# Expert numbers looked up by row and column of the candidates' staircase, four heads at a time, in place of a one-hot over 50 candidates a head

### Which function is being tuned?

```python
v1, i1 = lax.top_k(s1, 16)                       # best 16 of 128 row keys
v2, i2 = lax.top_k(s2, 16)                       # best 16 of 128 column keys
cand = v1[..., :, None] + v2[..., None, :]       # 16 x 16 sums
cidx = i1[..., :, None] * 128 + i2[..., None, :]
sc, j = lax.top_k(cand, 16)                      # best 16 of the sums
e = jnp.take_along_axis(cidx, j, axis=-1)        # the experts' numbers
g = jax.nn.softmax(sc, axis=-1)
a = gelu(einsum('nhkd,nd->nhk', pu[e], h))       # 128 rows of 4 KB a token
out = einsum('nhk,nhkd->nd', g * a, pv[e])       # and 128 more
```

### Which lines change?

A look-up's part now takes four heads, so a tile has two parts where it had eight. The position of a winner in the staircase is compared with the 16 starts of the staircase's rows, and the steps between the rows' numbers are summed, which gives the row key's number and the start of the row packed in one float; a few small operations take them apart; the column is position less start, and a one-hot over 16 columns gives the column key's number. The 50 candidates' expert numbers (`cidx`) are no longer formed. `fi` has a tile of its own, `taf` lies in it. The first tile's gathers wait for a part of four heads where they waited for one head. The plan's weight of a part changes, so the work beside the gathers is spaced anew.

```diff
+WHOLE = 1.5 * 2.0 ** 23
+LP = 2
+HPL = PH // LP
...
-    return [("pick", t, part) for part in range(PH + 2)] + [("e", t)]
+    return [("pick", t, part) for part in range(LP + 2)] + [("e", t)]
...
-        return 0.2, {"pick": 3.0 if 0 < s[-1] <= PH else 8.0, ...
+        return 0.2, {"pick": 7.5 if 0 < s[-1] <= LP else 7.0, ...
...
-                    if t == 0 and k % PK == 0:
-                        pool.wait_ge(head_picked, k // PK + 1)
+                    if t == 0 and k % (HPL * PK) == 0:
+                        pool.wait_ge(head_picked, k // (HPL * PK) + 1)
...
-                    link.add(dve.tensor_scalar(i1[:, :, 0, :], i1[:, :, 0, :], float(NKEYS), None, ALU.mult))
-                    link.wait()
-                    for src, dst in ((vv, cand), (i1, cidx)):
-                        for i, m, n, o in stair_runs():
...
+                    for i, m, n, o in stair_runs():
...
+                    link.add(dve.scalar_tensor_tensor(ff[:, :, 0, :], ff[:, :, 0, :], 64.0 * NKEYS,
+                                                      stairs[0:R, :].unsqueeze(1).to_broadcast([R, PH, PK]), ALU.mult, ALU.add))
                     link.wait()
                     top16(lambda x: top[0:R, x, :], lambda x: tat[0:R, x, :], lambda x: cand[0:R, x, :], PH)
+                    link.add(dve.tensor_copy(steps1[0:R, :, 0:1], ff[:, :, 0, 0:1]))
+                    link.add(dve.tensor_tensor(steps1[0:R, :, 1:PK], ff[:, :, 0, 1:PK], ff[:, :, 0, 0:PK - 1], ALU.subtract))
+                    link.wait()
                     link.add(dve.tensor_copy(taf[0:R], tat[0:R]))
...
                 def look_up(t, part):
-                    R, hh = ROWS[t], part - 1
-                    c = PH * t + hh
+                    R, c = ROWS[t], LP * t + part - 1
+                    hs = slice((part - 1) * HPL, part * HPL)
+                    four = [R, HPL, PK, PK]
+                    at, e = taf[0:R, hs, :], ef[0:R, hs, :]
...
-                    dve.tensor_tensor(hot[0:R], iota[0:R, :].unsqueeze(1).to_broadcast([R, PK, NCAND]),
-                                      taf[0:R, hh, :].unsqueeze(2).to_broadcast([R, PK, NCAND]), ALU.is_equal).then_inc(hot_step, 1)
-                    dve.wait_ge(hot_step, c * 2 + 1)
-                    dve.tensor_tensor(hot[0:R], hot[0:R], cidx[0:R, hh:hh + 1, :].to_broadcast([R, PK, NCAND]), ALU.mult).then_inc(hot_step, 1)
-                    dve.wait_ge(hot_step, c * 2 + 2)
-                    dve.tensor_reduce(ef[0:R, hh, :], hot[0:R], AX.X, ALU.add).then_inc(hot_done, 1)
+                    link.wait()
+                    link.add(dve.tensor_tensor(hot[0:R], at.unsqueeze(3).to_broadcast(four),
+                                               stairs[0:R, :].unsqueeze(1).unsqueeze(1).to_broadcast(four), ALU.is_ge))
+                    link.wait()
+                    link.add(dve.tensor_tensor(hot[0:R], hot[0:R], steps1[0:R, hs, :].unsqueeze(2).to_broadcast(four), ALU.mult))
+                    link.wait()
+                    link.add(dve.tensor_reduce(e, hot[0:R], AX.X, ALU.add))
+                    link.wait()
+
+                    link.add(dve.tensor_scalar(row2[0:R], e, 31.5, 1.0 / 64.0, ALU.subtract, ALU.mult))
+                    for op in (ALU.add, ALU.subtract):
+                        link.wait()
+                        link.add(dve.tensor_scalar(row2[0:R], row2[0:R], WHOLE, None, op))
+                    link.wait()
+                    link.add(dve.scalar_tensor_tensor(col[0:R], row2[0:R], 64.0, e, ALU.mult, ALU.subtract))
+                    link.wait()
+                    link.add(dve.tensor_copy(e, row2[0:R]))
+                    link.add(dve.tensor_tensor(col[0:R], at, col[0:R], ALU.add))
+                    link.wait()
+                    link.add(dve.tensor_tensor(hot[0:R], col[0:R].unsqueeze(3).to_broadcast(four),
+                                               iota[0:R, 0:PK].unsqueeze(1).unsqueeze(1).to_broadcast(four), ALU.is_equal))
+                    link.wait()
+                    i2 = fi[0:R].rearrange("p (h two) k -> p h two k", two=2)[:, hs, 1, :]
+                    link.add(dve.tensor_tensor(hot[0:R], hot[0:R], i2.unsqueeze(2).to_broadcast(four), ALU.mult))
+                    link.wait()
+                    link.add(dve.tensor_reduce(row2[0:R], hot[0:R], AX.X, ALU.add))
+                    link.wait()
+                    dve.tensor_tensor(e, e, row2[0:R], ALU.add).then_inc(hot_done, 1)
```

More of the change, by code:

```diff
@@ L281, in load_of @@
     if k in ("pick", "rd", "bias", "ln"):
-        return 0.2, {"pick": 3.0 if 0 < s[-1] <= PH else 8.0, "rd": 0.3 + 2.1 * LEN[s[1]] / 1024, "bias": 1.0, "ln": 6.5}[k]
+        return 0.2, {"pick": 7.5 if 0 < s[-1] <= LP else 7.0, "rd": 0.3 + 2.1 * LEN[s[1]] / 1024, "bias": 1.0, "ln": 6.5}[k]
     if k in ("kout", "fin", "ht", "c1", "c2", "c3", "tp", "vl", "lg", "ix"):
@@ L480, in streaming_step @@
             seen[0] += 1
-        elif s[0] == "pick" and s[2] == PH + 1:
+        elif s[0] == "pick" and s[2] == LP + 1:
             seen[1] += 1
@@ L545, in streaming_step @@
         eps = sb("eps", [P, 1])
-        iota = sb("iota_sb", [P, NCAND])
+        iota = sb("iota_sb", [P, PK])
         gain2, offset2 = sb("ln2_g_sb", [P, D]), sb("ln2_b_sb", [P, D])
@@ L589, in streaming_step @@
         iu = sb("key_at", [P, TMAX, 2 * PH, PK], U32)
-        cand, cidx = sb("cand", [P, PH, NCAND]), sb("cand_e", [P, PH, NCAND])
+        cand = sb("cand", [P, PH, NCAND])
+        fi, stairs = sb("key_at_f", [P, 2 * PH, PK]), sb("stairs", [P, PK])
         top, tat = sb("top", [P, PH, PK]), sb("top_at", [P, PH, PK], U32)
-        taf, ef = sb("top_at_f", [P, PH, PK]), sb("expert_f", [P, PH, PK])
-        hot = sb("one_hot", [P, PK, NCAND])
-        fi = hot[:].rearrange("p a b -> p (a b)")[:, 0:2 * PH * PK].rearrange("p (b k) -> p b k", k=PK)
+        taf, ef = fi[:].rearrange("p (h two) k -> p h two k", two=2)[:, :, 0, :], sb("expert_f", [P, PH, PK])
+        hot = sb("one_hot", [P, HPL, PK, PK])
+        spare = cand[:].rearrange("p a b -> p (a b)")
+        col, row2, steps1 = (spare[:, a:a + n * PK].rearrange("p (h k) -> p h k", k=PK)
+                             for a, n in ((PH * PK, HPL), (PH * PK + HPL * PK, HPL), (PH * PK + 2 * HPL * PK, PH)))
         tot = sb("total", [P, PH])
@@ L624, in streaming_step @@
         v_in = [sem(f"v_in{j}") for j in range(RV)]
-        (top_done, step, hot_step, hot_done, e_asked, e_given, picked, e_turned, e_copied, dot_done, gelu_done, w_done, w_turned, w_kept, w_set,
+        (top_done, step, hot_done, e_asked, e_given, picked, e_turned, e_copied, dot_done, gelu_done, w_done, w_turned, w_kept, w_set,
          v_used, acc_read, y_step, y_ready, y_out, root2_asked, root2_given, head_picked) = (sem(n) for n in (
-            "top_done", "pick_step", "hot_step", "hot_done", "exp_asked", "exp_given", "picked", "expert_turned", "expert_copied",
+            "top_done", "pick_step", "hot_done", "exp_asked", "exp_given", "picked", "expert_turned", "expert_copied",
             "dot_done", "gelu_done", "w_done", "w_turned", "w_kept", "w_set", "v_used", "acc_read", "y_step", "y_ready", "y_out",
@@ L691, in constants_in @@
                     for dst, src in ((ident[:], io["ident"]), (wfa[:], io["w_fa"]), (bfa[:], io["b_fa"]),
-                                     (mask[:], io["gla_mask"]), (reset[:], io["reset"][:, 0:NMAX]), (iota[:], io["iota"])):
+                                     (mask[:], io["gla_mask"]), (reset[:], io["reset"][:, 0:NMAX]), (iota[:], io["iota"][:, 0:PK])):
                         sp.dma_start(dst, src).then_inc(const_in, 16)
@@ L1624, in candidates @@
                     link.wait()
-                    i1 = fi[0:R].rearrange("p (h two) k -> p h two k", two=2)
+                    ff = fi[0:R].rearrange("p (h two) k -> p h two k", two=2)
                     vv = v[0:R, s].rearrange("p (h two) k -> p h two k", two=2)
-                    link.add(dve.tensor_scalar(i1[:, :, 0, :], i1[:, :, 0, :], float(NKEYS), None, ALU.mult))
-                    link.wait()
-                    for src, dst in ((vv, cand), (i1, cidx)):
-                        for i, m, n, o in stair_runs():
[L1631 to L1640, removed]
@@ new lines, in candidates @@
+                    for i, m, n, o in stair_runs():
+                        for x in range(m) if n > 1 else (0,):
+                            if n > 1:
+                                out = cand[0:R, :, o + x * n:o + (x + 1) * n]
+                                one = vv[:, :, 0, i + x:i + x + 1].to_broadcast([R, PH, n])
+                                two = vv[:, :, 1, 0:n]
+                            else:
+                                out = cand[0:R, :, o:o + m]
+                                one = vv[:, :, 0, i:i + m]
+                                two = vv[:, :, 1, 0:1].to_broadcast([R, PH, m])
+                            link.add(dve.tensor_tensor(out, one, two, ALU.add))
@@ L1647, in finish_pick @@
                     R = ROWS[t]
```

(10 more changed lines are left out.)

### What did one profiled run look like?

How to read it: one execution, slowest core, us unless ns; L and a number is a source line. 1 busy time by engine, 2 the same in 40 slices (tenths; PEclk the granted TensorE clock), 3 DMA queues, 4 the chain that set the end, 5 groups by cost and what they waited for, 6 DMA issues and landing times.

```text
span 4399.9 us, 37714 instructions
## 1 busy us (share of the span) xinstructions
PE 2682.6 (61%) x12614; PEld 1629.5 (37%) x12614; DVE 2563.9 (58%) x5983; ACT 502.4 (11%) x1153; POOL 2381.4 (54%) x2116
## 2 busy tenths in 40 slices
PE   8897075787637668876466667878762233232444
PEld 6686054466414334664233333446540000000000
DVE  2216979724595995326767998443678554554311
ACT  2301012300001112100002112210100000000000
POOL 0000544535565675445564766544766777777774
PEclk8698576689867776887777676679885556565666
DMA  4254587889989997799897998678997999999997
GB/s 100 61 160 113 195 246 230 302 282 322 329 301 304 339 352 270 266 311 328 301 319 261 346 358 291 232 273 290 354 354 283 357 375 375 364 363 358 389 374 289
DMA packets 661902, 1288.91 MB, mean 293 GB/s; under 512 B 94400, under 2 KB 387712, under 8 KB 661712
## 3 DMA queue, kind: packets, MB, share of 16 engines
q0 software_dynamic: 304128, 1107.43, 68.5%
q1 hardware_dynamic: 357584, 179.07, 14.6%
HBM read 1280.13 MB, written 6.20 MB: 292 GB/s over the span
## 4 chain that ended last, share of the span: by engine, by line
PE 33%; DVE 23%; DMA 20%; POOL 14%; issue 8%; ACT 2%; SPq 1%; DVEq 0%; POOLq 0%; ACTq 0%
PE ring L814 13%; POOL v_rows L787 8%; DVE u_rows L1711 7%; PE acc L1050 7%; DMA v_rows<-in_pv,expert_by_token 6%; POOL u_rows L777 5%; DMA w_blocks<-in_pkT 5%; PE ring L950 4%; DMA w_blocks<-in_w_in 3%; PE ring L820 3%; DVE stage L1525 3%; DVE m L1523 3%; DMA w_blocks<-in_w_pb 2%; PE turns L970 2%; DMA u_rows<-in_pu,expert 2%
## 5 line engine op out<-in xcount | busy, mean ns | idle before, releaser
L777 POOL DMA_INDIRECT u_rows<-in_pu,expert x1056 | 1223.6, 1159 | 1634.1 <-DVE dots L1711 911.8
L1711 DVE CUSTOM_DVE_ANT_0 u_rows<-u_rows,h 128x1024 f32<-128x1024 f32 x1056 | 1265.5, 1220 | 541.1 <-DMA u_rows<-in_pu,expert 525.3
L1050 PE MATMUL acc<-v_rows,columns 128*32 128x512 f32 x4224 | 796.8, 891 | 932.4 <-DMA v_rows<-in_pv,expert_by_token 931.5
L787 POOL DMA_INDIRECT v_rows<-in_pv,expert_by_token x1056 | 1157.5, 1096 | 365.4 <-issue 298.4
L814 PE MATMUL ring<-xT_sb,w_blocks 128*128 128x256 f32 (+1 forms) x3296 | 869.1, 424 | 194.7 <-DMA w_blocks<-in_pkT 105.4
L814 PEld LDWEIGHTS ring<-xT_sb,w_blocks 128*128 128x128 f32 x3296 | 683.7, 211 | 381.1 <-issue 163.2
L1050 PEld LDWEIGHTS acc<-v_rows,columns 128*32 128x32 f32 x4224 | 158.8, 141 | 1426.8 <-issue 1418.6
L1570 DVE TENSOR_TENSOR stage<-stage,ring 128x256 f32<-128x256 f32 (+1 forms) x64 | 27.4, 429 | 347.6 <-PE ring L814 347.6
L1523 DVE MAX8 m<-stage 128x8 f32<-128x384 f32 (+6 forms) x209 | 182.8, 874 | 1.3
L1525 DVE MATCH_REPLACE8 stage<-m,stage 128x384 f32<-128x384 f32 (+6 forms) x209 | 180.0, 861 | 0.0
L1545 DVE CUSTOM_DVE_ANT_0 stage<-ring,stage 128x128 f32<-128x128 f32 (+8 forms) x72 | 54.2, 753 | 205.2 <-PE ring L950 139.1
(11 more groups left out here) (198 smaller groups left out, 2558.3 us busy)
## 6 DMA issues: line engine op xcount, KB each, us to landing
w_blocks<-in_w_in SPq DMA_DIRECT2D x142, 512.0 KB
w_blocks<-in_w_pq SPq DMA_DIRECT2D x64, 512.0 KB
u_rows<-in_pu,expert POOLq DMA_INDIRECT x1056, 6.5
v_rows<-in_pv,expert_by_token POOLq DMA_INDIRECT x1056, 6.5
w_blocks<-in_w_out SPq DMA_DIRECT2D x32, 512.0 KB
w_blocks<-in_w_in SPq DMA_DIRECT2D x40, 256.0 KB
w_blocks<-in_w_pa SPq DMA_DIRECT2D x32, 256.0 KB
w_blocks<-in_w_pb SPq DMA_DIRECT2D x32, 256.0 KB
```

The source lines that it names most:

```text
L777: pool.indirect_dma_start(out=U[:, n % RU, :], out_offset=None, in_=io["pu"], in_offset=bass.IndirectOffsetOnAxis(ap=expert[:, t % 3, k:k ...
L787: pool.indirect_dma_start(out=VR[:, n % RV, :], out_offset=None, in_=io["pv"], in_offset=bass.IndirectOffsetOnAxis(ap=eT[:, t % 4, tk:tk + ...
L1050: last = pe.matmul(acc[TS * c:TS * (c + 1), half * 512:(half + 1) * 512], cols[:, x, c, a:a + TS], VR[:, n % RV, half * 512:(half + 1) * 5 ...
L1711: dve.tensor_tensor_reduce(U[:, n % RU, :], U[:, n % RU, :], h1[:, home(t), :], 1.0, 0.0, ALU.mult, ALU.add, dots[:, t % 2, k:k + 1]).then ...
```

### How fast was the old version?

| | |
|---|---|
| time, median of 3 runs | 4391.38 us (4390.62 to 4428.46) |
| the profiled execution: time, span | 4401.72 us, 4399.9 us |
| VectorE (DVE) busy | 2563.9 us, 58% |
| TensorE (PE) busy | 2682.6 us, 61% |
| GpSimd (POOL) busy, gather issue | 2381.4 us, 54% |
| gathers' share of 16 DMA engines | 68.5% |
| chain that ended last | PE 33%, DVE 23%, DMA 20%, POOL 14%, issue 8%, ACT 2% |

### Did it help?

The kernel now needs 3.1% less time.

The changed kernel takes 4269.32 us, median of 4 runs (4257.93 to 4270.58), against 4401.12 us before (4 runs, 4390.62 to 4428.46). The ratio is 0.9686, 95% interval 0.9634 to 0.9737: 3.1% faster. The profiled executions have spans of 4399.9 and 4268.8 us, 131 us apart.

A forecast was written before the change was run, and what follows sets the result against it. VectorE was taken to bound the kernel where most picks stand: seven tiles save about 46 us, longer parts where gathers set the pace cost about 10, so 4391 - 46 + 10 = 4355 us, range 4320 to 4388 in 8 cases of 10.

The forecast's parts named there:

- VectorE's work: In each tile's look-up: 24.3 us falls to 18.4 and candidates get cheaper, so a tile saves about 6.5 us.
- the picks of tiles 0 to 6: Stretches where VectorE is busy for 48.9 and 48.6 of 50 us; seven tiles save about 46 us.
- The spacing: Over the whole plan: spacing it anew can move the end by 20 us either way; not in the sum.
- The last two periods: Picks of tiles 7 and 8, where gathers set the pace (DMA share 0.92 to 0.95): no saving, about 10 us lost.
- hidden: In the picks of tiles 7 and 8: a look-up does not show in the time, as gathers set the pace.
- 10 us for the longer parts: Where gathers set the pace: parts of 9 us hold VectorE longer; four such lumps cost 2 to 3 us each.

### Why was the prediction wrong?

The prediction was 4355 us, with a range from 4320 to 4388; the kernel takes 4269.32. The direction was right and VectorE's work was right. What failed was the share of the time that hangs on other things than VectorE's work: where the dots are placed, and how VectorE's operations hold GpSimd up. Of the 131 us between the two profiled spans, the picks of tiles 0 to 6 account for 68, the last two full periods for 42, and the mixer stretches in between for 24; the end is 3 us longer.

**VectorE's work: right.** The prediction held that a tile saves 6.5 us of VectorE (24.3 us of look-up become 18.4, and less work on candidates). Its busy time fell by 57.5 us for nine tiles, 6.4 a tile.

**What that is worth in the picks of tiles 0 to 6: near, and somewhat less.** The prediction made it 46 us, VectorE being busy throughout there. With the new look-up alone, the plan spaced as before, the stretches of these picks became 36 us shorter (6.9, 11.2, 11.6 and 6.0).

**The spacing: the step that failed first.** The prediction said that spacing the plan anew "can move the end by 20 us either way" and put nothing for it into the sum. But its direction could be read from the diff. The lower weight of a pick puts fewer dots beside it: 31 in place of 35 before the second set's mixer, 24 for 28, 21 for 31 and 9 for 13 in the later picks, 22 dots in all. A dot is 1.3 us of VectorE, and in these picks VectorE is almost never free (busy for 94 to 97% of the time in those of tiles 2 to 6), so 22 x 1.3, about 29 us, left them. The dots went to mixer stretches, where VectorE is busy for only 61 to 66% of the time, and made those no longer. With the old look-up and the new weights alone the kernel took 4362.86 us against 4410.61, a gain of about 48 us; in its trace the pick stretches made 26 of it. With the new look-up and the old weights it took 4305.56, a gain of 2.3% where the whole change has 3.1%; the pick stretches there are 32 us longer than the change's.

**The last two periods: the second step that failed, and in sign.** The prediction said that a look-up is "hidden" where gathers set the pace, and charged 10 us for the longer parts. These two periods became 42 us shorter: GpSimd's gather instructions fell from 570.6 to 539.3 us, and its waits for dots from 12.3 us to none; together 43.6 us.

What sets the pace there is GpSimd, issuing one gather after the other: 0.94 us for an instruction and 0.30 us to the next, 518 times. A gather that starts while VectorE runs an operation with two sources in SBUF makes hardly any headway until that operation ends. An old head's look-up is a compare and a multiply, each of two sources, and a reduction. In the trace of before, of the gathers that started within such a compare or multiply with over 0.25 us of it left, all 67 were stretched by over 0.1 us; of the 16 that started so within the reduction, which has one source, none was. So the look-up was hidden from VectorE's point of view only. The Trainium skill says this of the two engines (SBUF — State Buffer, "Who interferes with whom"): a VectorE instruction with two SBUF inputs contends with a GpSimd instruction that reads SBUF, and one with at most one such input, outside its 2-port modes, does not. The trace agrees on both counts.

The 42 us have three parts, by what VectorE was doing when each lengthened gather started.

- The look-up's own holds fell from 11.1 us to 0.5. It runs 8 large two-source operations a tile in place of 16, and its gathers start late in them: over the whole trace, of the 23 gathers that started within the second two-source operation of either half of a new look-up part, none had more than 0.25 us of it left. That fits a held gather, which ends 0.81 us after the first operation, so that the next gather starts 0.30 us later, when the second operation of 1.22 us is nearly over; other lengths were not tried. Over the whole trace the new look-up's four two-source lines stretch gathers by 9 us, where the old one's two stretched them by 46.
- The dots held gathers for 52.7 us where they had held them for 73.1, about 20 us less, although there are 256 of them in both. They stretched 66 gathers by over 0.1 us, where they had stretched 107. Less other work of VectorE stands between the dots; that this is why was not tried by itself.
- The 12.3 us of waits for dots came while VectorE formed the candidates of a tile. They go with the spacing: with the new look-up and the old weights GpSimd still waited 10.5 us, with the old look-up and the new weights 0.6. The four new parts of 9 us, for which the prediction charged its 10 us, made GpSimd wait for no dot. The window of 349 GB/s from which it took that charge holds the 5.5 us of one such wait, behind the candidates.

The look-up and the spacing do not add up in these periods. The spacing alone took 3.7 us off them and the new look-up alone 23.6, the latter in the longest of its kernel's five executions; together they took 42.

Whether VectorE's time or the form of its operations counts was tested by adding operations to the changed kernel. With an old head's two two-source operations and one reduction at 8 places a period, results unused, the two periods took 39.6 us longer than the change's; with three reductions of the same duration in their place, 11.3 us. GpSimd's instructions grew by 39.6 and 11.6 us. So the form counts, and VectorE's time counts too. Only some 11 us of the 39.6 are gathers held by the added two-source operations themselves; 28 us, and about all of the 11 with reductions, are gathers held by dots that now fall otherwise. These are readings of one trace each: the times of the two kernels, 4295.25 us (4266.93 to 4304.51) and 4279.97 us (4270.02 to 4284.81), overlap.

**Left open.** The mixer stretches lost 24 us although they took in 22 more dots. They take 2559 us before, 2547 with the new look-up alone, 2545 with the new spacing alone, and 2535, 2521 and 2535 us in three traces of kernels that are alike up to the last two periods. Equal work thus differs by up to 15 us, so part of the 24 may be chance between executions; the rest is not explained. The prediction had no term for it.

So the gain of 131 us is made up of 68 us in the picks where VectorE sets the pace, 36 by the cheaper look-up and 32 by dots moved out of them; 42 us in the last two periods, where GpSimd sets the pace and was held back or kept waiting less; and 24 us in mixer stretches, cause open; less 3 us at the end. The first 68 are shown by exchanging look-up and spacing one at a time. Of the 42, some 11 are shown to be the look-up's two-source operations.

### What carries over to other kernels?

Where GpSimd issues gathers without a pause, an idle VectorE is not free: count the gathers that start within operations with two SBUF sources as time taken from GpSimd, and remember that added work can also move the other two-source operations onto the gathers, which here cost more than the added work's own holds. Reductions held no gather here. Where a plan is spaced by estimated weights, a changed weight is a change of its own; work out which engine is never free in the stretch that gains or loses work, before calling its effect chance.

### What did the runs show of the hardware?

- A GpSimd instruction that gathers 128 rows of 4 KB takes 0.94 us at the median and is followed by 0.30 us. Held by a two-source VectorE operation, it ends about 0.81 us after that operation does: its extra time is, at the median, what was left of the operation when it started, less 0.13 us, in dots, compares and multiplies alike. In the trace of before this befell 447 of the 469 gathers that started within a dot with over 0.25 us of it left; 21 of the other 22 had started within the first 0.05 us of the dot.
- Not every operation with one source leaves gathers alone. The layer norm's scaling of 1,024 elements, which has one tensor source, held 7 of the 8 gathers that started within it with over 0.25 us left, by the same rule (they ended 0.81 us after it); the look-up's reduction held none of 16.
- VectorE does not pay for it. The multiply of 800 elements took 0.99 us whether a gather was already running when it began (24 cases) or not (48), and the dot 1.22 us (573 and 483 cases). The Trainium skill (SBUF — State Buffer, "SBUF: two separate sides") has the pair of ports go to whichever instruction starts first, for the whole of it, and the other one block fully. The measurement shows this for a gather that comes second, and not for a VectorE operation that does.
- The dots themselves, 1,056 two-source operations of 1.22 us, are the largest cost of this kind: in the kernel before they stretched gathers by about 0.3 ms over the trace (337 us of the 404 by which gathers exceeded 0.937 us each, each put down to the operation under way when it started).
